# Two modulation vectors: their rows scaled and summed on VectorE instead of ScalarE and GpSimd

## What was changed

Each row is taken by VectorE in one instruction that multiplies it by its per-partition factor and adds it to `row_sums` (the first row of a vector by a multiplication alone). ScalarE's scaling and GpSimd's additions are gone, with the semaphore between them. ScalarE keeps issuing the loads. The rows are placed in VectorE's order by the same table; in the pair `j == 3` its first two come after the first stage, since the sum before is read only there.

```diff
@@ -473,7 +473,7 @@
                                                "late", "inner", "receptances", "scaled", "stored", "low_stored",
                                                "steps", "lora_tanh", "gathered", "blocks", "solved", "images", "gates")}
         R = {n: sem("scan_" + n) for n in ("load", "masks", "receptances", "late", "inverse", "zeroed", "steps", "entry", "own",
-                                           "square", "turned_blocks", "rows", "weighted", "values_stacked", "second_heads", "own_values", "done",
+                                           "square", "turned_blocks", "rows", "values_stacked", "second_heads", "own_values", "done",
                                            *("turned_" + n for n in TURNS))}
         E = {n: sem("second_" + n) for n in ("gate1", "gate2", "rows", "x", "ln2", "steps", "summed", "local", "var", "std", "normed", "h", "final", "stored")}
         rowld2 = [sem(f"whole_rows_slot_{b}_loaded") for b in range(RINGW)]
@@ -822,18 +822,6 @@
                     step(G.tensor_tensor(part, a[:, k + 1:, k:k + 1].to_broadcast(shape), a[:, k:k + 1, 0:k].to_broadcast(shape), ALU.mult))
                     step(G.tensor_tensor(a[:, k + 1:, 0:k], a[:, k + 1:, 0:k], part, ALU.add))
                 step(G.tensor_copy(at.rearrange("p r s -> p s r"), a))
-
-
-            features_stored(pool)
-            for i in range(ROWS_WHOLE):
-                pool.wait_ge(R["weighted"], i + 1)
-                if i % KT == 0:
-                    if i:
-                        there(pool, ("ms", 4))
-                    G.tensor_copy(row_sums, rring2[i % RINGW]).then_inc(R["rows"], 1)
-                else:
-                    pool.wait_ge(R["rows"], i)
-                    G.tensor_tensor(row_sums, rring2[i % RINGW], row_sums, ALU.add).then_inc(R["rows"], 1)
 
         @block.tensor
         def _(pe):
@@ -1512,8 +1500,6 @@
 
                 start = sum(map(sum, WEIGHTED[:j])) + sum(WEIGHTED[j][:part])
                 for i in range(start + first, start + min(end, WEIGHTED[j][part])):
-                    act.wait_ge(rowld2[i % RINGW], 16 * (i // RINGW) + 16)
-                    S_.activation(rring2[i % RINGW], rring2[i % RINGW], ACT.Copy, scale=csil[:, i % KT, 0:1]).then_inc(R["weighted"], 1)
                     if RINGW <= i + RINGW // 2 < ROWS_WHOLE:
                         whole_row(act, i + RINGW // 2)
 
@@ -2004,9 +1990,29 @@
                     return 3 if n >= EARLY else 0
                 return 1 if 3 < n < 7 else 2
 
+            def weighted_rows(j, part, first, end):
+
+                start = sum(map(sum, WEIGHTED[:j])) + sum(WEIGHTED[j][:part])
+                for i in range(start + first, start + min(end, WEIGHTED[j][part])):
+                    dve.wait_ge(rowld2[i % RINGW], 16 * (i // RINGW) + 16)
+                    if i % KT == 0:
+                        if i == 0:
+                            features_stored(dve)
+                        else:
+                            there(dve, ("ms", 4))
+                        ins = V.tensor_scalar(row_sums, rring2[i % RINGW], csil[:, 0, 0:1], None, ALU.mult)
+                    else:
+                        dve.wait_ge(R["rows"], i)
+                        ins = V.scalar_tensor_tensor(row_sums, rring2[i % RINGW], csil[:, i % KT, 0:1], row_sums, ALU.mult, ALU.add)
+                    ins.then_inc(R["rows"], 1)
+
             for j in range(BPAIRS):
                 turning = turns(j, "ABK") if j else first_turns
-                for n, ((name, g), _, _) in enumerate(FIRST_STAGE):
+                rows = 0
+                for n, ((name, g), _, reader) in enumerate(FIRST_STAGE):
+                    if reader == "s" and j != 3:
+                        weighted_rows(j, 0, rows, rows + 1)
+                        rows += 1
                     if j or n >= EARLY:
                         copy_first(j, name, g)
                     if j and 0 <= n - CHAIN_FROM < len(CHAIN):
@@ -2016,6 +2022,8 @@
                 finish(turning)
                 if j in SUMMED:
                     modulation_columns(SUMMED[j])
+                if j == 3:
+                    weighted_rows(j, 0, 0, ROWS_WHOLE)
                 if j == 4:
                     ready(dve, ("ms", 4))
                     step(V.tensor_scalar_add(scl2, modv[:, 4, :, 0], 1.0))
@@ -2032,11 +2040,13 @@
                     V.tensor_tensor(chunked(group(NK, g)), chunked(use(dve, key)[:, 0:span(g)]),
                                     pp[:, j, a:b, None].to_broadcast([P, b - a, T]), ALU.mult).then_inc(copy_done(key), 1)
                     next(values, None)
+                    weighted_rows(j, 1 + g, 0, ROWS_WHOLE)
                 key = ("rc", j)
                 V.tensor_tensor(RC, use(dve, key)[:, 0:2 * T], RH[j % 2], ALU.add).then_inc(copy_done(key), 1)
                 finish(values)
                 if j:
                     gated(j - 1)
+                weighted_rows(j, 4, 0, ROWS_WHOLE)
             last = BPAIRS - 1
             for link in CHAIN:
                 chain(last, *link)
```

## What the kernel has to compute

```python
def modulation(cvec, w_ada, b_ada):
    m = jnp.matmul(jax.nn.silu(cvec), w_ada) + b_ada
    return jnp.split(m[..., None, :], N_MOD, axis=-1)
...
sh1, sc1, g1, sh2, sc2, g2 = modulation(c, ada_w[l], ada_b[l])
...
mix_l = jnp.matmul(jnp.concatenate([ya_l, yb_l, yc_l], axis=-1), w_out[l])
xl = layer_norm(ALPHA * xl + g1 * mix_l, ln1_g[l], ln1_b[l])
xl = layer_norm(ALPHA * xl + g2 * sq_relu_mlp(xl * (1.0 + sc2) + sh2, w_up[l], w_down[l]),
                ln2_g[l], ln2_b[l])
```

## Where the time went without the edit

| | of the span of 1714.7 us |
|---|---|
| PE busy | 1228.2 us (72%) |
| DVE (VectorE) busy | 813.3 us (47%) |
| POOL (GpSimd) busy | 506.8 us (30%) |
| ACT (ScalarE) busy | 348.6 us (20%) |
| L836, POOL, addition of a row, 128x2048, x30 | 135.4 us, 4514 ns each, 965 to 1193 us |
| L1516, ACT, scaling of a row, 128x2048, x32 | 2002 ns each, 963.6 to 1183.3 us (start) |
| a row's load, ACT queue, 1024 KB, x28 | 6.3 us from issue to landing |
| chain that ended last | DMA 40%, PE 24%, DVE 15%, POOL 13% |

### Profiler output for the unedited kernel

How to read it: one execution, slowest core, us unless ns; L and a number is a source line. 1 busy time by engine, 2 the same in 40 slices (tenths; PEclk the granted TensorE clock), 3 DMA queues, 4 the chain that set the end, 5 groups by cost and what they waited for, 6 DMA issues and landing times.

```text
span 1714.7 us, 23045 instructions; the slowest of 8 cores (1695.6 to 1714.7 us)
## 1 busy us (share of the span) xinstructions
PE 1228.2 (72%) x9629; PEld 850.0 (50%) x9629; DVE 813.3 (47%) x1218; ACT 348.6 (20%) x551; POOL 506.8 (30%) x468
## 2 busy tenths in 40 slices
PE   3778799999799999899245435635667666666665
PEld 0346598998488887777145434634622111111111
DVE  0133655564743877889577496777723000000001
ACT  1244211113601233132202435334200000000000
POOL 1100223330140066876786547385000000000000
PEclk9877777999989999999566756667679999999999
DMA  9996876665712224342144647365959999999996
GB/s 291 326 319 198 245 197 217 216 218 181 256 47 62 87 87 128 104 142 76 43 141 98 231 148 230 136 224 157 300 35 306 344 334 344 330 342 338 341 340 250
DMA packets 110855, 360.50 MB, mean 210 GB/s; under 512 B 47180, under 2 KB 50776, under 8 KB 84128
## 3 DMA queue, kind: packets, MB, share of 16 engines
q1 hardware_dynamic: 85576, 270.71, 49.8%
q10 hardware_dynamic: 25176, 88.32, 16.0%
HBM read 336.92 MB, written 22.07 MB: 209 GB/s over the span
## 4 chain that ended last, share of the span: by engine, by line
DMA 40%; PE 24%; DVE 15%; POOL 13%; issue 5%; SPq 3%; ACT 0%; ACTq 0%; DVEq 0%; POOLq 0%
DMA buf<-w_up 13%; DMA buf<-w_down 9%; POOL buf L822 6%; POOL buf L823 6%; DMA buf<-ada 6%; PE bank L863 5%; DVE buf L1846 5%; PE bank L864 5%; PE bank L865 5%; DMA buf<-values_bonus_gates 3%; DMA buf<-diagonal_blocks 2%; DMA buf<-adarows 2%; DMA gate_rows<-buf 1%; PE bank L954 1%; DVE buf L1973 1%
## 5 line engine op out<-in xcount | busy, mean ns | idle before, releaser
L1180 PE MATMUL bank<-buf 128*64 128x512 f32 x1152 | 284.9, 620 | 135.4 <-DMA buf<-w_up 66.3
L863 PE MATMUL bank<-buf 128*128 128x330 f32 (+1 forms) x832 | 305.8, 368 | 4.5 <-DVE buf L1763 3.1
L864 PE MATMUL bank<-buf 128*128 128x330 f32 (+1 forms) x832 | 296.9, 357 | 0.0
L865 PE MATMUL bank<-buf 128*128 128x330 f32 (+1 forms) x832 | 296.1, 356 | 0.0
L1180 PEld LDWEIGHTS bank<-buf 128*64 128x64 f32 x1152 | 72.8, 139 | 331.1 <-DMA buf<-w_down 115.9
L2058 DVE TENSOR_TENSOR buf<-bank,buf 128x512 f32<-128x512 f32 x4 | 2.8, 692 | 394.2 <-PE bank L1180 394.0
L863 PEld LDWEIGHTS bank<-buf 128*128 128x128 f32 x832 | 167.6, 201 | 27.4 <-issue 12.0
L1846 DVE STREAM_TRANSPOSE buf<-buf 32x544 f32<-32x544 f32 (+1 forms) x192 | 133.1, 693 | 94.8 <-DMA buf<-values_bonus_gates 89.4
L864 PEld LDWEIGHTS bank<-buf 128*128 128x128 f32 x832 | 168.4, 202 | 8.5
L865 PEld LDWEIGHTS bank<-buf 128*128 128x128 f32 x832 | 167.6, 201 | 8.7
L836 POOL TENSOR_TENSOR buf<-buf 128x2048 f32<-128x2048 f32 x30 | 135.4, 4514 | 64.0 <-ACT buf L1516 60.7
(11 more groups left out here) (230 smaller groups left out, 1423.6 us busy)
## 6 DMA issues: line engine op xcount, KB each, us to landing
buf<-w_up SPq DMA_DIRECT2D x64, 1024.0 KB, 32.8
buf<-w_down SPq DMA_DIRECT2D x64, 1024.0 KB, 32.9
buf<-ada SPq DMA_DIRECT2D x32, 1024.0 KB, 10.7
buf<-adarows ACTq DMA_DIRECT2D x60, 512.0 KB, 6.5
buf<-adarows ACTq DMA_DIRECT2D x28, 1024.0 KB, 6.3
buf<-wst SPq DMA_DIRECT2D x52, 512.0 KB, 4.5
buf<-w_out SPq DMA_DIRECT2D x16, 1024.0 KB, 16.5
scaled_keys<-buf ACTq DMA_DIRECT2D x24, 544.0 KB, 4.9
```

The costliest lines, as they stand in the source:

```text
L863: pe.matmul(dst, wh[slot][:, c], high, start=k == 0, stop=False)
L864: pe.matmul(dst, wh[slot][:, c], rest, start=False, stop=False)
L865: mm = pe.matmul(dst, wl[slot][:, c], high, start=False, stop=k == KT - 1)
L1180: mm = pe.matmul(dst[hs, :], lhs, piece[:, columns(b, h)], start=first, stop=last_one)
```

## Expected

VectorE was taken to set the pace from about 957 to 1195 us, shifts reaching the end nearly one for one; 74 - 44 - 8 + 6 = +28 us gave 1739 us, range 1719 to 1760.

## Timing with the edit

Change in run time: +0.68%.

The changed kernel took 1721.3 us against 1708.5 us for the kernel before (medians of 14 runs each); the ratio is 1.0068, 95% interval 1.0048 to 1.0088, so it is some 11.6 us slower (0.0068 x 1708.5). The forecast was 28 us. The two profiled executions happen to lie the other way (1716.5 us before, 1714.7 after), so the spans of their pages do not show the change.

A forecast was written before the change was run, and what follows sets the result against it.

The forecast's parts named there:

- The price of a row: VectorE's 32 added instructions over 128x2048, estimated at 2.3 us each from shorter ones, add 74 us.
- GpSimd's additions stop VectorE's short instructions: Beside GpSimd's 4.5 us additions short VectorE instructions stand still; taking the additions away returns 44 us in all.
- ScalarE's 64 us counted as nothing: ScalarE's 64 us were held to be off the path, so their removal has no term in the sum.
- Six microseconds for waits on the row loads: The ring of four rows is refilled only when VectorE has passed, which adds 6 us of waits.
- Eight microseconds absorbed in idle time: Two rows (4.6 us) fall into a wait for values and some 3 us of TensorE waits are absorbed: 8 us off.

## Afterwards

### Why the prediction was wrong: the direction held, the size was more than twice the measured one

The change made the kernel slower because the row work that it gave to VectorE costs VectorE more than VectorE gets back, in a stretch where VectorE sets the pace (from the first centring of a pair of heads to the last modulation columns, about 945 to 1228 us with the change). Its 32 row instructions take 73.1 us there. In return its other 322 instructions, which GpSimd's additions no longer stop, take 45.9 us less (205.8 before, 159.9 after, mean of eight cores), and its waits 13.0 us less; the stretch grew from 270.3 to 283.3 us, and the kernel by 11.6 us, from 1708.5 to 1721.3. The forecast was 1739, a growth of 28: the time lies within the range at its low end, but most of the chance was put on slower by over 1%, which did not come.

The two large terms held:

- The price of a row, 2.3 us by extrapolation from short instructions, 74 us in all: 2351 ns and 73.1 us in the trace. Right, the total with a little luck: 30 rows took 0.05 us more each than put, and the two rows that are only multiplied 1282 ns, about 1 us less each. That they lie on the path is shown by cutting the 30 to 16 columns: the kernel became about 51 us faster than the changed one, and the rest of the 63.5 us cut off turned mostly into 12.5 us of waits for row loads.
- GpSimd's additions stop VectorE's short instructions, worth 44 us: 45.9 in the traces. Right, and shown alone: with GpSimd's additions in the kernel before cut to 16 columns, a 128x64 scaling on VectorE fell from 4580 to 313 ns and the 322 instructions to 160.0 us. The Trainium skill, SBUF — State Buffer, section Who interferes with whom, says that VectorE and GpSimd share a pair of SBUF ports, for which VectorE contends when it reads two SBUF inputs or runs in a mode that uses both ports, and that in such a mode whoever issues first has the pair for its whole instruction while the other fully blocks; the trace agrees, as a scaling of 4.57 us ends within 0.1 us of the addition beside it, while the transposes keep their 735 ns.
- ScalarE's 64 us counted as nothing: right as far as shown. With the scaling put back on ScalarE, and only the additions on VectorE, the stretch was again 283.3 us; the kernel before was not run without the scaling alone.

The steps on the waits failed:

- Six microseconds for waits on the row loads, because a load takes some 6 us and VectorE reaches a row every 4 to 5: this step failed. In the changed kernel VectorE never waits for a row's load. The step set one load against the distance of one row, but the four buffers let a load start several rows ahead: rows 4 to 31 were asked for 21 us (median) before VectorE took them, took 6.5 us to land, and the rows came 7.1 us apart on average.
- Eight microseconds absorbed in idle time: 3 for TensorE, 4.6 for two rows placed ahead of the third of VectorE's four waits for loads of `values_bonus_gates`. The waits for TensorE fell by 5.2 us, from 6.0 to 0.8. The two rows measured 3.6 us, but the wait after them fell only from 10.7 to 10.0: this part failed too.
- The row loads' effect on the waits for the values was left out, that is, put at nothing. The rows' loads and the values' loads run at the same time. Before, ScalarE and GpSimd used VectorE's first wait to work through rows and so called for more of them just then; on the slowest core the values took 13.2 us to land, with two rows beside them, and 9.2 after, with none. The first wait fell from 22.7 to 17.2 us and the second from 11.8 to 10.1, all four from 53.7 to 45.9. With the loads of rows 4 to 31 left out of the kernel before, the first wait fell to 16.6 us and all four to 38.5.

So of the 15 us between the forecast growth (28) and that of the stretch (13.0), 6 are the row waits that did not come, 7 the shorter first and second waits that the sum left out, and about 3 the two main terms, which were each a little better than put; against them, 2 of the 8 us to be absorbed did not come (5.2 and 0.7 measured), and the rest is rounding and overlap. Two large terms of opposite sign, each right to within 5%, left a difference in which the small ones decide.

### What to carry to other kernels

When two engines hinder each other, the price of moving the work from one to the other is not its duration but duration less the hindrance it ends: here 73.1 less 45.9 us, and still a loss, since the stretch belongs to the engine that took the work. A large term on each side makes the small ones, the waits, decide the size, so they have to be read wait by wait. Here row loads that one engine asked for while another waited for its own load lengthened that wait; moving the work to the waiting engine put some of them behind the wait: the first of four waits fell by 5.5 us, while the third, with row loads still beside the values, hardly fell (10.7 to 10.0 us).

### What was not expected

Making GpSimd's additions nearly free in the kernel before gave 45.8 us of VectorE's time back but shortened the stretch only by 34.1 us, as the waits for values rose by 13.8: GpSimd's slowness had also been holding row loads away from the values, which in the second wait took 18.4 us to land instead of 12.2. And leaving 28 megabytes of row loads out shortened the waits for values by 15.2 us but the kernel by only 7.6, as VectorE's other instructions took 6.7 us more, probably because more of GpSimd's additions fell beside them. The multiplication of a row by a per-partition factor takes 1282 ns on VectorE, the multiplication with an addition of a second tensor 2351, an addition alone on VectorE 2291 and on GpSimd 4514.
